# Sixty-four-wide inverse, overflow step inside the experts' block, paired slab loads, one last block

**Profile.** The page is one execution under the profiler, slowest core; times in us unless marked ns, Lnnn a source line. Parts: engine busy times, 40 slices in busy tenths (PEclk is TensorE's granted clock), DMA queues, the critical chain, the costliest instruction groups (busy, mean ns, idle before and its releaser), DMA issues. The chain is left out here.

```text
span 2653.8 us, 44248 instructions
## 1 busy us (share of the span) xinstructions
PE 2447.3 (92%) x20113; PEld 1668.8 (63%) x20113; DVE 607.3 (23%) x1305; ACT 303.6 (11%) x609; POOL 144.7 (5%) x196
## 2 busy tenths in 40 slices
PE   7999989998999989999999999999769898589976
PEld 6677778886777754443535445353458786478865
DVE  1432310002432311010101101010143426333332
ACT  0222200000221111000000000000023112100000
POOL 1000000000000000000000000000040353000000
PEclk8999989998999979999999999999879557889988
DMA  7322524344222539999999999999532000423320
GB/s 277 127 80 67 195 72 173 129 159 162 95 80 80 190 136 341 389 384 376 410 370 411 370 391 394 372 412 370 209 87 97 0 1 9 187 70 130 137 83 16
DMA packets 165241, 533.56 MB, mean 201 GB/s; under 512 B 16028, under 2 KB 31295, under 8 KB 148671
## 3 DMA queue, kind: packets, MB, share of 16 engines
q1 hardware_dynamic: 158960, 529.86, 52.9%
q10 hardware_dynamic: 6094, 0.88, 0.2%
HBM read 529.67 MB, written 1.05 MB: 200 GB/s over the span
## 5 line engine op out<-in xcount | busy, mean ns | idle before, releaser
L182 PE MATMUL bank<-hT,ring 128*128 128x256 f32 x3280 | 745.5, 387 | 18.0 <-PEq L479 14.4
L182 PEld LDWEIGHTS bank<-hT,ring 128*128 128x128 f32 x3280 | 631.4, 194 | 118.6 <-issue 29.7
L182 PE MATMUL bank<-ring,moe_he 128*32 128x512 f32 (+1 forms) x6144 | 579.6, 539 | 0.4 <-DVE moe_he L1624 0.4
L182 PEld LDWEIGHTS bank<-ring,moe_he 128*32 128x32 f32 x6144 | 199.2, 110 | 375.8 <-issue 373.9
L182 PE MATMUL bank<-ring,moe_actT 128*32 128x256 f32 x5376 | 293.0, 379 | 0.0
L182 PEld LDWEIGHTS bank<-ring,moe_actT 128*32 128x32 f32 x5376 | 174.6, 110 | 117.2 <-issue 3.4
L1675 DVE TENSOR_TENSOR moe_act<-moe_silu,bank 128x512 f32<-128x512 f32 (+1 forms) x48 | 26.9, 617 | 540.6 <-PE bank L182 540.6
L182 PE MATMUL bank<-cffn_act,ring 128*128 128x256 f32 x352 | 79.7, 379 | 0.4 <-DVE cffn_act L1285 0.4
L182 PE MATMUL bank<-ffn_act,ring 128*128 128x256 f32 x352 | 79.4, 379 | 0.0
L182 PEld LDWEIGHTS bank<-cffn_act,ring 128*128 128x128 f32 x352 | 66.8, 190 | 9.8 <-DVE cffn_act L1285 0.8
L182 PEld LDWEIGHTS bank<-ffn_act,ring 128*128 128x128 f32 x352 | 66.9, 190 | 9.1
(11 more groups left out here) (617 smaller groups left out, 1999.1 us busy)
## 6 DMA issues: line engine op xcount, KB each, us to landing
ring<-in_moe_w_down SPq DMA_DIRECT2D x56, 2048.0 KB, 13.7
ring<-in_moe_w_gate SPq DMA_DIRECT2D x32, 2048.0 KB, 16.6
ring<-in_moe_w_up SPq DMA_DIRECT2D x32, 2048.0 KB, 10.6
ring<-in_w_in SPq DMA_DIRECT2D x29, 2048.0 KB, 8.4
ring<-in_moe_w_gate SPq DMA_DIRECT2D x32, 1536.0 KB, 7.9
ring<-in_moe_w_up SPq DMA_DIRECT2D x32, 1536.0 KB, 8.3
ring<-in_w_up SPq DMA_DIRECT2D x10, 2048.0 KB, 9.8
ring<-in_w_out SPq DMA_DIRECT2D x6, 2048.0 KB, 7.8
```

The costliest lines, as they stand in the source:

```text
L182: ins = pe.matmul(out, lhsT, rhs, start=start, stop=stop, **kw)
```

**Starting point.**

| stretch (us) | stage | PE busy | DVE busy | granted clock |
|---|---|---|---|---|
| 1850 to 1900 | last expert, scatter | 42.40 | 9.89 | 0.98 |
| 1900 to 1950 | overflow step, norms | 18.52 | 22.60 | 0.64 |
| 2050 to 2100 | `attend` begins | 40.36 | 28.10 | 0.67 |
| 2100 to 2150 | levels of the inverse | 49.36 | 12.69 | 0.50 |
| 2150 to 2200 | levels of the inverse | 48.63 | 16.60 | 0.51 |
| 2300 to 2350 | norms, feed-forward begins | 20.51 | 15.24 | 0.61 |
| 2550 to 2600 | feed-forward ends, norm, p | 29.25 | 19.08 | 0.80 |
| 2600 to 2654 | gate, output | 35.49 | 14.48 | 0.83 |

**Task.**

```python
# first block ends with a mixture of 8 experts, two per token:
x = x + moe_swiglu(rmsnorm(x), ...)           # 8 experts, inner width 3584
# second block:
z = rms_norm(h, pre_mix_norm) @ w_in
o_rw  = rwkv7_mixer(...)    # 6 heads; here: chunks of 64 tokens, each with a 64 x 64 triangular inverse
o_nsa = nsa_mixer(...)      # 6 heads: compressed, selected and window attention
o_s5  = s5_mixer(...)       # complex linear scan over time
h = h + rms_norm(concatenate([o_rw, o_nsa, o_s5]) @ w_out, post_mix_norm)
f = conv_ffn(rms_norm(h, pre_ffn_norm), w_up, conv_w, conv_b, w_down)    # inner width 2816
h = h + rms_norm(f, post_ffn_norm)
e = rms_norm(p @ w_ple, ple_norm)             # p: 256 x 256
h = h + sigmoid(h @ w_ple_gate) * e
```

**Modification.** Four parts. The overflow step becomes part of the experts' block: the last expert's last 128 inner columns are left to it, and its weights are loaded as soon as the last transposes have freed their buffers. The inverse keeps only the two 64 x 64 chunks of each matrix, one in the upper and one in the lower quadrant of the array, so that each product is 24 matmuls of 64 x 64 weights and 32 columns instead of 12 of 128 x 128 and 64 columns; the masked copies for all five levels are made beforehand by GpSimd. The scan's block issues only two slabs of the feed-forward network, and each of the two norms behind it two more. The last norm, `ple` and `finish` become one block, `last_norms`, in which p arrives early, the gate's products run by input tile, and the output is turned as its tiles come.

```diff
...
-    rmsnorm(m, m.xT[:], m.hT, "pre_ffn_norm_2")
+    m.ahead += 2
+    rmsnorm(m, m.xT[:], m.hT, "pre_ffn_norm_2", extra=load_ple)
+    m.ahead = 10 ** 6
...
-    rmsnorm(m, m.hT[:], None, "post_ffn_norm_2", add_to=m.xT)
...
+LAST_BLOCK = D_FFE // P - 1
+
+
+def waves(e):
+
+    return WAVES if e < N_EXPERTS - 1 else (WAVES[0], (16, 11))
...
-        extra_jobs(m, x)
...
-                k.step(g_.memset(x.spread[:, :, N_EXPERTS, :], 0.0))
                 k.step(g_.memset(x.stepf[:], 0.0))
                 k.step(g_.memset(x.stepf[:, 0:1], float(N_EXPERTS)))
+                k.step(g_.memset(x.stepf[:, N_STEPS:N_STEPS + 1], float(N_EXPERTS - 1)))
+                k.step(g_.memset(x.stepf[:, 2 * N_STEPS:2 * N_STEPS + 1], float(LAST_BLOCK)))
...
+    def count(eng):
+        eng.wait_ge(steps_ready.sem, 1)
+        return eng.value_load(x.steps[0:1, 3 * N_STEPS:3 * N_STEPS + 1], min_val=1, max_val=N_STEPS)
...
             scatter(N_EXPERTS - 1)
             m.settle(pe, sc_ready)
+            with pe.Fori(0, count(pe)) as i:
+                pe.wait_ge(w_in.sem, i * 48 + 48)
+                for b, w in ((4, wg), (5, wu)):
+                    for k in range(KD):
+                        ins = pe.matmul(m.bank[b][:, 0:T], w[:, k, :], m.hT[:, k, :], start=k == 0, stop=k == KD - 1)
+                ins.then_inc(pair_ready.sem, 1)
+                pe.wait_ge(hid_ready.sem, i + 1)
+                for q in range(KD):
+                    ins = pe.matmul(m.bank[q // 2][:, (q % 2) * T:(q % 2 + 1) * T], x.wd[:, q * P:(q + 1) * P], x.hidden,
+                                    start=True, stop=True)
+                ins.then_inc(down_done.sem, 1)
...
+            with act.Fori(0, count(act)) as i:
+                act.wait_ge(pair_ready.sem, i + 1)
+                act.activation(x.most, m.bank[4][:, 0:T], ACT.Silu).then_inc(sig_ready.sem, 1)
...
-                v.tensor_copy(x.steps[:], x.stepf[:])
+                v.tensor_copy(x.steps[:], x.stepf[:]).then_inc(steps_ready.sem, 1)
+                v.tensor_scalar(x.spread[:, 0, N_EXPERTS, :], x.spread[:, 0, N_EXPERTS - 1, :], -1.0, float(2 * CAP - 1),
+                                ALU.mult, ALU.add)
+                v.tensor_copy(x.spread[:, 1, N_EXPERTS, :], x.spread[:, 1, N_EXPERTS - 1, :])
...
             add(N_EXPERTS - 1)
-
...
+        @block.sync
+        def _(sp):
+            src = [a[f"moe_w_{n}"][0].rearrange("e (k p) (f n) -> p e f k n", p=P, n=P) for n in ("gate", "up")]
+            down = a["moe_w_down"][0].rearrange("e (f p) n -> p e f n", p=P)
+            m.issue(sp, m.number[("2", "kv")])
+            m.clear_last(sp)
+            sp.wait_ge(at_ready.sem, half * N_EXPERTS)
+            sp.sem_inc(step_added.sem, 1)
+            with sp.Fori(0, count(sp)) as i:
+                e = sp.value_load(x.steps[0:1, bass.ds(i + N_STEPS, 1)], min_val=0, max_val=N_EXPERTS - 1)
+                f = sp.value_load(x.steps[0:1, bass.ds(i + 2 * N_STEPS, 1)], min_val=0, max_val=D_FFE // P - 1)
+                sp.wait_ge(step_added.sem, i + 1)
+                for to, w in ((wg, src[0]), (wu, src[1])):
+                    sp.dma_start(to, w[:, bass.ds(e, 1), bass.ds(f, 1), :, :].rearrange("p a b k n -> p (a b k) n"))\
+                        .then_inc(w_in.sem, 16)
+                sp.dma_start(x.wd, down[:, bass.ds(e, 1), bass.ds(f, 1), :].rearrange("p a b n -> p (a b n)")).then_inc(w_in.sem, 16)
+            m.issue(sp, m.ahead)
     m.end_block()
 
...
         self.rho, self.kappa, vch = rw[:, 0:3, :], rw[:, 3:6, :], rw[:, 6:9, :]
         self.beta, self.alpha = av, t3
-        LT, X = (slot(2, 1536 * i, 12, P) for i in range(2))
-        XT, PP = (slot(3, 1536 * i, 12, P) for i in range(2))
+        LT, X, XT, PP = (slot(2, 768 * i, 12, CHUNK) for i in range(4))
         self.XT, self.LT, self.X, self.PP = XT, LT, X, PP
-        self.KT, self.QB, self.QK = slot(3, 3072, 12, CHUNK), slot(4, 0, 12, CHUNK), slot(4, 768, 12, CHUNK)
-        LM = m.hT[:, 0:6, :].rearrange("p k n -> p (k n)").rearrange("p (a n) -> p a n", a=12)
-        rounds = slot(2, 3072, 2, T)
+        self.KT, self.QB, self.QK = slot(2, 3072, 12, CHUNK), slot(4, 0, 12, CHUNK), slot(4, 768, 12, CHUNK)
+        LM = [slot(3, 768 * i, 12, CHUNK) for i in range(5)]
...
 
                     def blocks(n, bank0, lhsT, rhs, part):
                         w = 2 ** n
                         for i in range(12):
-                            x = rhs[:, i, :].rearrange("p (b u w) -> p b u w", u=2, w=w)[:, :, part, :]
-                            o = m.bank[bank0 + i // 6][:, i % 6 * 64:(i % 6 + 1) * 64].rearrange("p (b w) -> p b w", w=w)
-                            ins = pe.matmul(o, lhsT[:, i, :], x, start=True, stop=True)
+                            for c in range(2):
+                                x = rhs[R2[c], i, :].rearrange("p (b u w) -> p b u w", u=2, w=w)[:, :, part, :]
+                                o = m.bank[bank0 + c][R2[c], i * 32:(i + 1) * 32].rearrange("p (b w) -> p b w", w=w)
+                                ins = pe.matmul(o, lhsT[R2[c], i, :], x, start=True, stop=True)
                         return ins
 
-                    for keys, queries, bank0 in ((self.beta, self.alpha, 4), (self.alpha, self.beta, 0)):
-                        for b, i0, n in HALF_BANKS:
-                            for j in range(n):
-                                h, p, t = (i0 + j) // 6, (i0 + j) % 6 // 2, (i0 + j) % 2
-                                ins = pe.matmul(m.bank[bank0 + b][:, j * P:(j + 1) * P], keys[R2[h], p, t * P:(t + 1) * P],
-                                                queries[R2[h], p, t * P:(t + 1) * P], start=True, stop=True)
-                            mat_ready.on(ins)
+                    products(self.beta, self.alpha, 4)
+                    products(self.alpha, self.beta, 6)
+                    scores(0)
+                    scores(1)
...
-                    pe.wait_ge(mat_out.sem, 8)
-                    scores(0)
-                    scores(1)
                     pe.wait_ge(x_in.sem, 1)
                     pe.wait_ge(turned_out.sem, 6)
                     for n in range(1, LEVELS + 2):
...
-                            p_ready.on(blocks(n, 4, LM, X, 0))
+                            p_ready.on(blocks(n, 4, LM[n - 1], X, 0))
...
-                    for dst, bank0, mask, at in ((LT, 4, self.upper, 0), (X, 0, self.low0, 4)):
-                        for b, i0, n in HALF_BANKS:
-                            v.wait_ge(mat_ready.sem, at + b + 1)
-                            mat_out.on(v.tensor_tensor(dst[:, i0:i0 + n, :], m.bank[bank0 + b][:, 0:n * P]
-                                                       .rearrange("p (a n) -> p a n", a=n), compact(mask, n), ALU.mult))
-                    v.wait_ge(mat_out.sem, 8)
-                    lm_ready.on(v.tensor_tensor(LM, LT, compact(self.levels[:, 1, :], 12), ALU.mult))
-                    x_in.on(v.tensor_tensor(X, X, compact(m.ident[:], 12), ALU.add))
+                    masked(LT, 0, 4, self.strict)
+                    masked(X, 1, 6, self.low0)
+                    v.wait_ge(mat_out.sem, 4)
                     soften(0)
+                    v.tensor_tensor(X, X, compact(self.unit, 12), ALU.add)
+                    k.step(v.tensor_tensor(XT, LT, compact(self.up0, 12), ALU.mult))
+                    k.step(v.tensor_tensor(XT, XT, compact(self.unit, 12), ALU.add), x_in)
                     soften(1)
...
-                            for h in range(2):
-                                xs = first(six(X, h), w)
-                                x_out.on(v.tensor_tensor(xs, xs, out_of(6 + h, w), ALU.subtract))
+                            for c in range(2):
+                                xs = first(X[R2[c]], w)
+                                x_out.on(v.tensor_tensor(xs, xs, out_of(6 + c, R2[c], w), ALU.subtract))
                         if a + 2 < n_heads:
                             soften(a + 2)
                         if n <= LEVELS:
                             v.wait_ge(dxt_ready.sem, n)
-                            for h in range(2):
-                                xs = second(six(XT, h), w)
-                                xt_out.on(v.scalar_tensor_tensor(out=xs, in0=out_of(4 + h, w), scalar=self.nfh[:, n, :],
-                                                                 in1=xs, op0=ALU.mult, op1=ALU.add))
+                            for c in range(2):
+                                xs = second(XT[R2[c]], w)
+                                xt_out.on(v.scalar_tensor_tensor(out=xs, in0=out_of(4 + c, R2[c], w),
+                                                                 scalar=self.nfh[R2[c], n, :], in1=xs, op0=ALU.mult, op1=ALU.add))
...
-                            for h in range(2):
-                                pp_out.on(act.activation(first(six(PP, h), w), out_of(4 + h, w), ACT.Copy))
+                            for c in range(2):
```

(178 more changed lines are left out.)

129 lines of the change are left out of this document (51 added, 78 removed).

**Estimate beforehand.** Blocks being serial, four stages were taken to pay separately: overflow step 17 us, attention 36, behind the scan 14, tail 28, summing to 95 us. Predicted 2564 us, range 2544 to 2586, faster at 0.97.

**Outcome.** Run time went down by 4.2%.

The kernel after the change takes 2545.64 us as the median of four runs (2544.86 to 2546.55), beside 2658.69 (2656.22 to 2658.9) before. The ratio is 0.9577, with an interval of 0.956 to 0.9594: 113.05 us less, near the fast end of the forecast range of 2544 to 2586. The profiled span falls from 2653.8 to 2544.2 us, by 109.6. Most of the rest of the difference is one of runs: the profiled run of before lay 2.55 us under its median, that of after 0.6 over.

The account below looks back on a forecast made before the run.

Parts of the forecast that it names:

- the levels of the inverse: Attention stage: five levels, each 23.6 us before, save about 28 us together.
- the tail: From p's first transpose to the span's end: embedding, its norm and most output overlap other work; end about 28 us earlier.
- The inverse: Attention stage: smaller matrix products and half-sized preparation gain 36 us in all.
- the preparation: Attention stage, ahead of the levels: half-sized, it saves about 8 us.
- two quadrants in turn and half the columns: Attention stage: these bring a product from 5.38 to 2.5 us, so three products save 8 us a level.
- softmax, copies and updates between the products then become the limit: Attention stage: other work between shortened products sets the pace and gives back 2 to 3 us of 8 per level.
- The forecast's strongest rival: Attention stage: no quadrant overlap, 0.22 us per small matmul; 14 products add 76 us, ending at 2668; slower given 0.02.
- The clock stays low: Attention stage: TensorE, practically always busy at half clock before, keeps that low clock after the change.
- The overflow step: Experts' end: early weights save about 11 us idle, warmer clock 2.5, a given-up inner block about 4; 17 us.
- Behind the scan: After the scan: the scalar engine's 15.53 us wait for slab issues falls to 1 to 2; gain 14 us.

**Why the forecast held, and which of its steps failed.**

The kernel became 113.05 us faster (2658.69 to 2545.64). The main cause is that a product of the triangular inverse fell from 5.38 to 2.77 us, 14 times, because two quadrants of the matmul array now work at once. Next comes the tail behind the feed-forward network, where a load, block boundaries and element-wise steps no longer stand in a row with the matmuls. Two smaller causes are the overflow step of the experts, whose weights now come early, and fewer slab loads issued in the scan's block. With the old inverse put back alone the kernel took 2591.27 us, with the old tail alone 2582.88, with all slabs issued in the scan's block 2560.04: 45.6, 37.2 and 14.4 us, 97.2 together. The overflow step, with the inner block that the last expert gave up, is 18.6 by the two traces, and the norm and projection behind it took 2.5 us more. That makes 113.3. So close a match is partly luck: 3.0 of the 45.6 are a slower scan, which comes and goes between these kernels. The sum shows that the parts do not interact by more than a few us. The time lies in the forecast range (2544 to 2586, with 2564 as the likeliest), but at its edge: the sum was 95 us, and two terms, the levels of the inverse and the tail, were 15 us short together.

**The inverse: right cause, one step wrong.** Forecast were 28 us from the five levels and 8 from the preparation; the traces show 34.6 and 6.35. That a product falls from 5.38 to about 2.5 us was nearly right: it took 2.77. Of the two reasons given for it, two quadrants in turn and half the columns, only the first was borne out. The failed step is the one after it, that "softmax, copies and updates between the products then become the limit, and give back 2 to 3" of the 8 us that a level saves. They never became the limit. A level fell from 23.60 to 16.20 us, TensorE was busy for 48.69 of 50 us between 2090 and 2140, and idle for 0.27 us in a level. Fourteen products that are 2.61 us shorter make 36.5 us, and 34.6 arrived. A hint stood in the profile of before: with levels of 23.6 us, VectorE was busy for only 12.69 us in 50, about 6 in a level, which left it room in a level of 16; whether its chained updates would also hide was open until the run.

**Why a product fell.** The smaller shape is not the reason. With the same 24 matmuls in another order, all twelve of the upper quadrant ahead of the lower's, a product took 4.92 us and the kernel 2576.92, 31.3 more. Nor did half the columns help: the scan's 48 records with 64 columns, which stay in a quadrant for twelve at a time, took 4.28 us before, at the same granted clock of 0.50. (A record is one entry of the trace; each of these matmuls leaves two.) With the lower quadrant's matmuls left out a product still took 2.77 us, the five levels 78.9 us instead of 78.6, and the kernel 2545.68. So in alternation one quadrant's matmuls hide wholly behind the other's: the product costs what twelve matmuls in one quadrant cost. The forecast's strongest rival, small matmuls that keep the large one's 0.22 us and don't overlap (10.8 us a product, 2668 us in all), failed on both counts: a record in a single quadrant takes 102 to 115 ns, half of 0.22 us, and alternation halves it again to 58. Two is not the end: unchanged products of the same stage, with 64 columns and the same granted clock of 0.50, go round all four quadrants and take 1.56 us for 48 records, 33 ns each. They alternate between two banks as the inverse's do, so the number of quadrants, and not the banks, fits the difference. An inverse spread over four quadrants was not tried.

**The clock stays low: right.** It is granted at 0.50 to 0.51, 1.2 GHz, throughout the levels, as before, with the engine busy 97% of the time. The gain there came at that clock, and not from a higher one.

**The tail: term mis-sized, 28 forecast, 36.0 measured (37.2 when undone).** The forecast looked at the 21.6 us between p's first transpose and the gate's first matmul, and took the gate's 30.19 us as fixed. But the stretch to shorten begins where the feed-forward network ends: from its last copies to the gate's first matmul 40.92 us became 15.31, which is 25.6. Behind the gate 16.5 us became 5.7, which is 10.8: one sigmoid, one multiplication and one addition, each over everything, the transposes, the copies and the stores had stood in a row, and now only the last tile's do. The gate itself took 30.55 us instead of 30.19, though it holds the sums of the embedding's norm (1.10 us) and most of the output's transposes: before, its first pair of output tiles took 9.5 us (2607.11 to 2616.62) and each later pair 6.91. The granted clock was 0.75 over that first pair, behind 10 us in which the engine was busy for 2.3, and 1.00 after it. Now it is 1.00 from the gate's first matmul, behind 12.9 us with 11.3 busy.

**The overflow step: right, 17 forecast, 18.6 measured.** The idle time ahead of the step went from 12.83 to 1.12 us and the first 16 matmuls from 6.19 to 3.72, 14.2 together, and the start of the span to the scatter, with the inner block given up, became 4.4 shorter. That stretch differs by up to 2.6 us between the kernels with the change, so the 4.4 are rough. Not foreseen were 1.0 and 1.5 us more in the norm and the projection behind the step; the projection took between 108.4 and 111.8 us in kernels that do not differ before its end, so its part is not shown to be the step's. With its weights asked for late, but the step still in the experts' block, the kernel took 2562.21 us, and the stretch from the scatter to the norm 11.1 us more: 9.1 of waiting and 2.0 in the first 16 matmuls, at a granted clock of 0.64 instead of 1.00. This shows the early load, and not the saved block boundary, to be the larger part of the step's 14.2.

**Behind the scan: right, 14 forecast, 15.3 measured.** The wait fell from 15.53 to 0.27 us, and came back at 15.19 when all slabs were issued in the scan's block.

**Not foreseen: 2.6 us in the scan**, where the granted clock was 0.90 instead of 0.87. It was 0.87 again with the old inverse, with the overflow step's weights asked for late and with the lower quadrant's matmuls left out, and 0.90 in the other runs. The three edits lie in different places, and the kernel that ran one quadrant after the other kept 0.90, so the 2.6 us can't be put down to a part of the change. Why it rises earlier in some kernels was not settled.

**What to carry to other kernels.**

Where half of a matmul's weights are zero, split it into quadrants and alternate between them matmul by matmul: the order decides (2.77 against 4.92 us for the same 48 records), and a second quadrant's work can be free. Look then for rows of the same kernel that use more quadrants (here 1.56 us with four). Before subtracting a "new limit" from a gain, read the other engines' busy time in that very stretch against its new length. A stretch of short serial operations between blocks is best measured from the end of one large stage to the first matmul of the next and from its last matmul to the end, since waits for loads, block boundaries and a cold start all lie in it.

**What the runs showed of the hardware beyond that.**

- A quadrant left idle saves nothing: 24 records in one quadrant and 48 in two both took 2.77 us. At the same granted clock, 48 in four took 1.56.
- TensorE at 1.2 GHz with 97% of its time busy: in the levels a high busy share went with the lower clock for 78 us, as it did before for over 100.
- With more than two slabs issued together, the issue itself takes time: the first two took 1.00 us, and in the kernel that issues all six, the third took 3.58, the next two 10.26 and the sixth 5.26.
- The granted clock of a stretch, and with it its time, differs between kernels with the same instructions in it: the projection took 108.4 us at 0.97 to 112.8 at 0.92, and the scan 88.3 at 0.90 or 91.3 at 0.87. With the overflow step's weights asked for late both were slow, and the kernel lost 16.6 us where the step lost 11.1; a causal link was not shown.
